# The order of VectorE's maxima and scaling, and of the turned steps, in the prompt attention stage of a hybrid attention and mixture-of-experts step

### What does this kernel compute?

```python
sc = einsum('bqghd,bngd->bghqn', q, kc) * scale           # compressed, 63 blocks: unit C
pc = softmax(where(mc, sc, NEG)); oc = pc @ vc
ss = einsum('bqghd,bgqsd->bghqs', q, ksel) * scale        # causal: unit L
osel = softmax(where(ms, ss, NEG)) @ vsel
sw = einsum('bqghd,bsgd->bghqs', q, kw) * scale           # window of 512: unit W
ow = softmax(where(mw, sw, NEG)) @ vw
o = gates[..., 0:1] * oc + gates[..., 1:2] * osel + gates[..., 2:3] * ow
...
s = einsum('bqhd,bmhd->bhqm', mq, mk) * HEAD_DIM ** -0.5  # memory of 256 rows: unit M
o_mem = softmax(s) @ mv
```

### What does the change do?

VectorE's order changes for a wide unit behind a narrow one (L behind C, and L behind M): its maxima now stand ahead of the narrow unit's scaling. `DUE` changes in two places: the pass of C takes at most one step, and that of the first W unit of a query tile at most four. The sum over a query tile stays 28 steps.

```diff
-    DUE = {"L": 3, "W": 3, "M": 2, "C": 2}
+    DUE = lambda kind, c: {"L": 3, "W": 4 if c == 0 else 3, "M": 2, "C": 1}[kind]
...
-        room = DUE[UNITS[x][0]] if x < len(UNITS) and UNITS[x][1] >= 4 else len(pending)
+        room = DUE(UNITS[x][0], UNITS[x][2]) if x < len(UNITS) and UNITS[x][1] >= 4 else len(pending)
...
-                first = x < len(UNITS) and not wide(x) and not (x and wide(x - 1))
+                first = x < len(UNITS) and not (x and wide(x - 1))
```

### What does the profiler show before the change?

The page is one execution under the profiler, slowest core; times in us unless marked ns, Lnnn a source line. Parts: engine busy times, 40 slices in busy tenths (PEclk is TensorE's granted clock), DMA queues, the critical chain, the costliest instruction groups (busy, mean ns, idle before and its releaser), DMA issues.

```text
span 2504.2 us, 69267 instructions
## 1 busy us (share of the span) xinstructions
PE 2439.6 (97%) x30488; PEld 2069.9 (83%) x30488; DVE 932.9 (37%) x2572; ACT 628.2 (25%) x1635; POOL 484.5 (19%) x475
## 2 busy tenths in 40 slices
PE   9999999989999999999999999999999999999997
PEld 4555568756666545999999999999999999999995
DVE  2232246377675434253233233233232322332323
ACT  1112131267665243111111111111111111111110
POOL 0000021100000223123213213223222232232322
PEclk9999999999999999999999999999999999999999
DMA  6000053150002734979879879889989889899996
GB/s 219 14 26 15 24 179 103 56 179 1 2 1 81 198 118 132 349 241 306 311 268 312 304 279 310 308 276 316 317 275 325 312 282 320 299 316 313 299 324 245
DMA packets 271005, 535.64 MB, mean 214 GB/s; under 512 B 31504, under 2 KB 82936, under 8 KB 270621
## 3 DMA queue, kind: packets, MB, share of 16 engines
q1 hardware_dynamic: 226652, 474.88, 53.2%
q0 software_dynamic: 33664, 48.71, 8.6%
q10 hardware_dynamic: 10384, 7.58, 1.1%
HBM read 492.75 MB, written 43.48 MB: 214 GB/s over the span
## 4 chain that ended last, share of the span: by engine, by line
PE 62%; DMA 2%; DVE 0%; POOL 0%; issue 0%; SPq 0%; ACT 0%; POOLq 0%; ACTq 0%; DVEq 0%
PE first_out L2497 38%; PE eo L2497 19%; PE eo L2351 2%; PE first_out L2351 2%; DMA cache_rows<-summed_rows 0%; DMA out_xp<-w_up 0%; DMA summed_rows<-window_rows,row_index_cur 0%; DMA slot_tokens_gates<-token_gate_s,dest_s 0%; POOL summed_rows L2288 0%; PE first_out L2429 0%; PE etp L2375 0%; SPq L2257 0%; PE erp L2397 0%; DMA slot_rows<-slot_tokens_gates 0%; ACT hT_e L2561 0%
## 5 line engine op out<-in xcount | busy, mean ns | idle before, releaser
L2497 PE MATMUL first_out<-rg_oret,cache_rows 128*64 128x128 f32 (+27 forms) x8192 | 496.4, 283 | 0.0
L2497 PE MATMUL first_out<-rg_oret,w_up 128*64 128x128 f32 (+27 forms) x8192 | 496.3, 283 | 0.0
L2497 PEld LDWEIGHTS first_out<-rg_oret,cache_rows 128*64 128x64 f32 x8192 | 489.9, 137 | 2.6 <-DVE rg_oret L2814 0.8
L2497 PEld LDWEIGHTS first_out<-rg_oret,w_up 128*64 128x64 f32 x8192 | 490.0, 137 | 1.7
L2497 PE MATMUL eo<-rg_oret,mixT 128*64 128x128 f32 (+27 forms) x7936 | 484.7, 284 | 0.0
L2497 PEld LDWEIGHTS eo<-rg_oret,mixT 128*64 128x64 f32 x7936 | 475.4, 137 | 4.8 <-DVE rg_oret L2841 2.2
L2288 POOL DMA_INDIRECT summed_rows<-window_rows,row_index_cur x149 | 235.4, 1580 | 1019.8 <-ACT window_rows L2613 983.8
L2836 DVE TENSOR_SCALAR window_rows<-first_out,b_up_cur 128x128 f32<-128x128 f32 (+27 forms) x256 | 93.3, 364 | 889.8 <-PE first_out L2497 889.4
L370 PE MATMUL zp<-w_in,xnT 128*128 128x512 f32 (+3 forms) x816 | 299.8, 522 | 1.5 <-DMA w_in<-in_w_mem_kv 0.7
L2627 ACT ACTIVATE window_rows<-window_rows 128x128 f32<-128x128 f32 (+27 forms) x256 | 82.1, 321 | 835.4 <-DVE window_rows L2836 835.4
L370 PEld LDWEIGHTS zp<-w_in,xnT 128*128 128x128 f32 x816 | 146.4, 190 | 133.1 <-issue 114.8
(11 more groups left out here) (546 smaller groups left out, 2076.8 us busy)
## 6 DMA issues: line engine op xcount, KB each, us to landing
cache_rows<-in_w_up SPq DMA_DIRECT2D x64, 2048.0 KB
w_up<-in_w_up SPq DMA_DIRECT2D x64, 2048.0 KB
mixT<-in_w_down SPq DMA_DIRECT2D x64, 2048.0 KB, 8.3
w_in<-in_w_in SPq DMA_DIRECT2D x3, 2048.0 KB, 12.2
x<-in_x_prompt SPq DMA_DIRECT2D x8, 512.0 KB, 3.9
w_up<-in_x_prompt SPq DMA_DIRECT2D x8, 512.0 KB, 3.7
summed_rows<-window_rows SPq DMA_DIRECT2D x8, 512.0 KB, 2.7
h_rows<-h SPq DMA_DIRECT2D x8, 512.0 KB, 3.6
```

The source lines that it names most:

```text
L2497: mm = nc.tensor.matmul(out[own], weights[:, own], rows_in, start=start, stop=stop)
```

### How long did it take before?

| what | value |
|---|---|
| time, median of 3 runs | 2507.54 us (2506.84 to 2509.44) |
| the profiled execution: time, span of its trace | 2505.89 us, 2504.2 us |
| mean granted clock of TensorE | 0.992 |
| PE, DVE, ACT busy over the span | 97%, 37%, 25% |
| PE, DVE, ACT busy from 600 to 700 us | 95.0, 70.0, 66.6 of 100 us |
| PE, DVE, ACT busy from 700 to 760 us | 53.8, 41.6, 38.5 of 60 us |
| PE idle from 585 to 790 us, before scores, on exponentials of L and W units | 7.0 us, 10 times |
| the same, on exponentials of M units | 6.0 us, 4 times |

### What did the forecast say?

The prediction took the prompt stage's loop of scores, maxima and exponentials, not TensorE's throughput, as the bound. Costs of 6.8 and 2.6 us, 9.4 in all, less one for overlap, gave 2516.0 us, range 2509.5 to 2520.0.

### What happened to the run time?

Run time stayed within half a per cent, up by 0.4%.

The kernel after took 2517.35 us (median of 6 runs, 2516.43 to 2519.77), the kernel before, with the further runs made beside it, 2507.99 us (6 runs, 2505.53 to 2510.51). The ratio is 1.004, with a 95% interval of 1.003 to 1.005: 9.4 us slower. The profiled execution of the kernel after took 2517.31 us.

A forecast was written before the change was run, and what follows sets the result against it.

The forecast's parts named there:

- the loop of scores, maxima and exponentials: Prompt stage: exponentials free the banks for the next scores; a step is free only where it fits under this loop.
- The fourth step costs 1.7 us in each query tile, 6.8 us: First window unit: a fourth turn, waiting for its buffer, starts the memory unit's scores 1.7 us later; four tiles, 6.8 us.
- The memory unit's turn waits in tiles 4 and 5, 1.3 us each, 2.6 us: Behind the memory unit: its scaling follows the maxima, so its first turn comes later, 1.3 us each in two tiles, 2.6 us.
- One step less at the compressed unit frees nothing: Compressed unit: the next unit's scores need its add, so TensorE only waits instead; nothing gained.
- Of the earlier maxima behind the compressed unit nothing is left: Behind the compressed unit: maxima at most about 0.68 us earlier, but the late scaling delays the next unit; about nothing left.
- The sum of 9.4 us, less one: Whole kernel: 6.8 and 2.6 us make 9.4 us, with one taken off for partial overlap, giving 2516.0 us.
- The other way, a loop with slack that hides the step and keeps the earlier maxima: Rival: fourth step hides, earlier maxima keep 0.68 us in eight places, 5.4 us, giving 2502.1 us; chance of faster 0.04.

### Why was the prediction right?

The main cause: the moved step is the fourth turn of the first window pass, and it can start only behind that pass's exponentials. ScalarE copies out the second turn, whose buffer the fourth takes, after the exponentials. In the four query tiles this pass grew from 18.07 to 25.83 us, 7.76 of the 8.94 us that the stretch lost. With the moved step alone, and VectorE's order untouched, the pass grew by 7.27 us; with the second copy made ahead of the exponentials, and the rest of the change kept, by only 3.06 us. So the order of the copies accounts for 4.70 us of this. The rest is the step's own work on TensorE: with the copy made early, TensorE had no recorded wait within these passes, and the exponentials ended 0.4 to 0.8 us ahead of the memory unit's scores.

The prediction set out from the loop of scores, maxima and exponentials: that loop, not TensorE's throughput, was to set the pace. In the first window pass this holds only in part. Before the change TensorE had no recorded wait within that pass, and in query tile 5 the exponentials ended at 658.24 us, 0.17 us ahead of the memory unit's scores:

```profile
658.04 0.20 ACT L1404 ACTIVATION_READ_ACCUMULATOR P<-scores,neg_max 128x1 f32 x1
```

So a fourth step adds its own work there even where its buffer is free, the 3.06 us above. The prediction's terms, one by one:

- *The fourth step costs 1.7 us in each query tile, 6.8 us.* Right in mechanism, a little small: it was 1.74 to 2.14 us, 7.76 in all. The mis-sized terms are the turn and the value product: forecast at 0.4 us and at 0.85 (the rest up to 660.1), they took 0.56 and 1.02 us in tile 5, from the turn's start at 662.22 to the product's at 662.78 and to the scores' at 663.80. The late scaling of the compressed unit added little: without it, with the moved step alone, the passes were together only 0.49 us shorter.
- *The memory unit's turn waits in tiles 4 and 5, 1.3 us each, 2.6 us.* Right: the passes grew by 1.34 and 1.38 us, 2.72 in all, with the new order alone as in the whole change, and by nothing with the moved step alone. VectorE now stands idle for 3.28 us in front of these maxima, where the scaling had run before, so putting them first gained nothing there.
- *One step less at the compressed unit frees nothing.* Nearly: its four passes lost 0.54 us together. The next scores wait for the compressed unit's add, and TensorE now idles there, 2.7 us in all.
- *Of the earlier maxima behind the compressed unit nothing is left.* Wrong: this term was put at about nothing and was a gain. Against the kernel with the moved step alone the new order shortened the four L passes by 22.27 - 20.61 = 1.66 us, and the window passes behind them gave back 25.83 - 25.34 = 0.49 us. About 1.2 us were kept.
- *The sum of 9.4 us, less one.* The stretch grew by 8.94 us, the time by 9.36 us. That 9.4 came so near is luck in part: the fourth step's larger price (0.96 us) and the gains that the sum left out (1.65 us at the compressed unit and the L unit behind it) nearly cancel. The deduction of one for overlap has no wait that answers to it. The last 0.4 us of the time lie outside the stretch and within the scatter of the runs.
- *The other way, a loop with slack that hides the step and keeps the earlier maxima.* It did not come. That slack does exist, but one pass later: with the step moved on to the memory unit's pass, where TensorE waited 1.3 to 1.6 us for exponentials, and VectorE's order as before, the stretch was 0.33 us shorter and the time could not be told from that of before (2510.67 against 2507.40 us, ratio 1.0004, 0.9993 to 1.0016).

The two parts do not add. Alone, VectorE's order lengthened the stretch by 6.76 us and the moved step by 7.31 us, 14.07 together, but the whole change by 8.94. With the order alone the compressed unit's turn is the third step of the L pass and waits up to 2.2 us there for the late scaling (3.85 us in four tiles). The moved step takes that turn out of the pass and spares this wait.

### What carries over to other kernels?

In a pipeline of several engines a piece of work is free only in a pass where its engine waits, and only if its inputs and its buffer are ready before that wait ends; look up both in the timeline before moving it. With two buffers, the step two places later starts only when the copy of the earlier one has been made, so the copying engine's order of work sets where a step may stand. When an engine's operations are reordered, ask both what becomes earlier and who waits for the one put off: here one operation moved ahead had an idle engine in front of it, and the one put off had a reader.

### What did the runs show of the hardware?

ScalarE took its work strictly in the order given: the copy at 661.51 us, whose data had been turned by about 659.8, waited for two exponentials, and TensorE idled 1.02 us for it. The Trainium skill's page "PSUM — Partial Sum Buffer", section "Engine vs sequencer instructions", calls the queues of ScalarE, VectorE and GpSimd strict FIFO, and by that the trace agrees.

With a third turn buffer the fourth turn would, by the program's waits, take the buffer of the first, whose copy is made ahead of the exponentials; the wait might go without a new order. The Trainium skill's page "PSUM — Partial Sum Buffer", section "Specifications (TRN2)", gives 8 banks of 2 KiB in each partition. By that page's figure, as an estimate, this stage's tiles fill them: two score tiles of 4 KiB, two turn buffers and two output tiles of 2 KiB. No run here shows it, and a third buffer was not tried.
